# Preparing the prompt's recurrence in the column projections, and loading the sampled attention's first inputs a stage earlier

### What is the reference?

```python
q = (silu(hq) * HGRN_DK ** -0.5)
f = lb + (1.0 - lb) * sigmoid(hf)
o, s_new = gla_scan(q, 1.0 - f, v, log(f), s0, chunk)
o = rmsnorm(o, gnorm) * silu(hg)

def step(s, xs):                       # gla_scan, one chunk
    qc, kc, vc, fc = xs
    cum = cumsum(fc, axis=2)
    decay = exp(where(tri, cum[t] - cum[s], NEG))
    att = einsum('bhtk,bhsk,bhtsk->bhts', qc, kc, decay)
    o = einsum('bhts,bhsv->bhtv', att, vc) + einsum('bhtk,bhkv->bhtv', qc * exp(cum), s)
    last = cum[:, :, -1:, :]
    s = exp(last) * s + einsum('bhsk,bhsv->bhkv', kc * exp(last - cum), vc)
```

### Which lines change?

`columns_rotary` gets eight units of work, half a head each (512 tokens), in rounds 3 to 10. GpSimd loads the unit's forget and query columns from `zT`; ScalarE and VectorE make the decays, keys and queries; GpSimd stores one block for each tile to a new scratch tensor `hp`. The output gates are multiplied by their sigmoid there as well. The loops of this phase are written out. `hgrn_prompt_stage` then loads, for each of eight tiles, one block of `hp` and one of values and gates, and holds only the tile's products; two heads' query scaling goes to GpSimd. A new class `Ahead` has fixed places for the sampled attention's first weights, row numbers and first rows, which are loaded in `prompt_stage`; in `sample_stage` the second half of the weights and the folding of queries move behind the first pieces.

```diff
+HROW = 4 * P + 3 * P // 2 + (HG - 1) * HNS + 1
 def columns_rotary(...):
+    def gpsimd(pool):
+        def load(m):
+            h, half = m // 2, m % 2
+            cols = slice(half * HC, (half + 1) * HC)
+            if half == 0:
+                pool.wait_ge(stored[h % 2], 16 * (HH // 2 + h // 2) + 32)
+            pool.wait_ge(prep_done, m)
+            pool.dma_start(fs, d["zT"][HH + h, :, cols]).then_inc(prep_loaded, 16)
+            pool.dma_start(hq, d["zT"][h, :, cols]).then_inc(prep_loaded, 16)
+        def store(m):
+            h, half = m // 2, m % 2
+            pool.wait_ge(prep_done, m + 1)
+            pool.dma_start(d["hp"][half * TH:(half + 1) * TH, :, h * HROW:(h + 1) * HROW].rearrange("t p n -> p t n"),
+                           block).then_inc(prep_stored, 16)
...
+        for m in range(PREP):
+            if m:
+                store(m - 1)
+            load(m)
...
     def vector(dve):
+        def differences(m):
...
+            dve.wait_ge(f_sigmoid, m + 1)
+            nc.vector.tensor_scalar(key, fs, -1.0, nlbc[:, h:h + 1], ALU.add, ALU.mult).then_inc(key_ready, 1)
+            dve.wait_ge(q_sigmoid, m + 1)
+            step(nc.vector.scalar_tensor_tensor(out=hq, in0=sq, scalar=DK ** -0.5, in1=hq, op0=ALU.mult, op1=ALU.mult))
+            dve.wait_ge(log_ready, m + 1)
+            step(nc.vector.tensor_tensor_scan(cum, reset, fs, 0.0, ALU.mult, ALU.add))
+            dve.wait_ge(prep_stored, 16 * m)
...
+        def factors(m):
+            dve.wait_ge(exps_ready, m + 1)
...
+                                    Rl.unsqueeze(3).broadcast_to([P, TH, HG, HGS]), ALU.mult).then_inc(prep_done, 1)
-        with dve.Fori(0, NT) as i:
+        for i in range(rounds):
             split(i, 0)
+            if 0 <= i - FIRST - 1 < PREP:
+                factors(i - FIRST - 1)
             split(i, 1)
-            rotary(i)
...
+            if 0 <= i - FIRST < PREP:
+                differences(i - FIRST)
+            if i < NT:
+                rotary(i)
...
     def scalar(act):
+        def sigmoids(m):
...
+            act.wait_ge(prep_loaded, 32 * m + 32)
+            nc.scalar.activation(fs, fs, ACT.Sigmoid).then_inc(f_sigmoid, 1)
+            nc.scalar.activation(sq, hq, ACT.Sigmoid).then_inc(q_sigmoid, 1)
...
+        for i in range(rounds):
+            m = i - FIRST
+            if 0 <= m < PREP:
+                sigmoids(m)
+            if m >= PREP - 1:
+                gate_sigmoids(m - PREP + 1)
             evict(i, 0, (0,))
+            if 1 <= i <= NT:
+                keep_keys(i - 1)
+            if 0 <= m < PREP:
+                logs(m)
+            evict(i, 0, (1,))
+            if 0 <= m < PREP:
+                exps(m)
+            evict(i, 0, (2,))
             evict(i, 1)
+            if i < NT:
+                keep_queries(i)
...
+class Ahead:
...
+    def load_weights(self, sp, d):
+        sp.dma_start(self.w1_raw, d["cmp_w1"].rearrange("p (c j n) -> p c j n", c=2, j=16)).then_inc(self.w1_loaded, 16)
...
 def prompt_stage(k, d, res, stash, ident, ahead):
     def sync(sp):
...
+        ahead.load_weights(sp, d)
...
     def gpsimd(pool):
         nc.gpsimd.memset(zero, 0.0).then_inc(zeroed, 1)
+        ahead.number_rows(nc, pool, d)
+        ahead.rows(nc, d, ahead.xc, 0, 0)
...
 def sample_stage(k, d, stash, ident, c0, ahead):
     def sync(sp):
-        sp.dma_start(w1_raw, d["cmp_w1"].rearrange("p (c j n) -> p c j n", c=2, j=16)).then_inc(w1_loaded, 16)
...
     def gpsimd(pool):
-        pool.dma_start(pages.bitcast(I32), d["pages"]).then_inc(pages_loaded, 16)
-        pool.dma_start(lane, d["lane8"]).then_inc(pages_loaded, 16)
...
-        cmp_rows(0, 0)
         cmp_rows(0, 1)
...
 def hgrn_prompt_stage(k, d, ident):
     def sync(sp):
+        for i in range(QT):
+            sp.dma_start(flat(rows[i]), d["hp"][i]).then_inc(loaded[i], 16)
+            sp.dma_start(flat(vg[i]), d["zh"][tile(i), :]).then_inc(loaded[i], 16)
...
+    def gpsimd(pool):
+        for i in range(QT):
+            pool.wait_ge(loaded[i], 32)
+            if i >= 2:
+                pool.wait_ge(att_ready, i - 1)
+            for h in range(2, HH):
+                decayed(nc.gpsimd, i, h).then_inc(qR_pool, 1)
...
     def vector(dve):
+        query(0)
+        query(1)
+        masked(0)
+        masked(1)
+        for i in range(QT):
+            u = i % 2
+            if i + 2 < QT:
+                query(i + 2)
             dve.wait_ge(state_summed, i + 1)
             for h in range(HH):
-                ins = nc.vector.scalar_tensor_tensor(out=S[:, h], in0=S[:, h], scalar=last[:, u, h:h + 1],
+                ins = nc.vector.scalar_tensor_tensor(out=S[:, h], in0=S[:, h], scalar=own[i]["last"][:, h],
                                                      in1=ps[:, 6 + u, h * P:(h + 1) * P], op0=ALU.mult, op1=ALU.add)
             ins.then_inc(S_ready, 1)
             dve.wait_ge(root_ready, i + 1)
...
+            if i + 2 < QT:
+                masked(i + 2)
```

More of the change, by code:

```diff
@@ L479, in project, with recurrence_row @@
             Before(banks_read, None, None, rows_stored))
+def recurrence_row(block):
+    cuts = {}
+    at = 0
+    for name, words in (("ek", P), ("qh", P), ("qe", P), ("kl", P), ("near", 3 * P // 2), ("R", (HG - 1) * HNS), ("last", 1)):
+        cuts[name] = block[:, :, at:at + words]
+        at += words
+    return cuts
 def columns_rotary(k, d, res, hT, wbuf, wsplit, ident, rows_out, before):
@@ L495, in columns_rotary @@
     skv, wkv = k.buf(KVW), k.buf(KVW)
+    TH, PREP, FIRST = QT // 2, 2 * HH, 3
+    HC = TH * P
+    fs, hq, key, cum = (k.buf(HC) for _ in range(4))
+    block, reset = k.buf(TH, HROW), k.buf(HC)
     assert k.low <= SECOND
+    k.low = 2 * KD * TPAD
+    gate, sg = k.buf(TH, 512), k.buf(TH, 512)
     k.low = THIRD
     z = k.buf(2, N, W3)
+    lower, nlbc, Rl = Lower(k, d, "hp"), k.buf(HH), k.buf(TH, HG)
     assert k.low <= k.high
+    sq = cum
+    own = recurrence_row(block)
+    near = own["near"].rearrange("p t (g a s) -> p t g a s", a=3, s=SUB)
     s = lambda what: k.sem(f"cols_{what}")
@@ new lines, in columns_rotary, with gates, load_gates, gate_rows @@
+    tiled = lambda a: a.rearrange("p (t n) -> p t n", t=TH)
+    def gpsimd(pool):
[12 more added lines that the diff above has]
+                           block).then_inc(prep_stored, 16)
+        def gates(half):
+            return d["zh"][half * HC:(half + 1) * HC, 512:1024].rearrange("(t p) n -> p t n", p=P)
+        def load_gates(half):
+            pool.wait_ge(gate_stored, 16 * half)
+            pool.dma_start(gate, gates(half)).then_inc(gate_loaded, 16)
+        def gate_rows(half):
+            pool.wait_ge(gate_sigmoid, half + 1)
+            nc.gpsimd.tensor_tensor(gate, gate, sg, ALU.mult).then_inc(gated, 1)
+            pool.wait_ge(gated, half + 1)
+            pool.dma_start(gates(half), gate).then_inc(gate_stored, 16)
+        pool.wait_ge(stored[0], 32)
+        pool.dma_start(lower.logits, d["lb_logits"].rearrange("p (a h) -> p a h", a=2)).then_inc(lower.loaded, 16)
+        pool.dma_start(reset, d["reset"]).then_inc(reset_loaded, 16)
+        for m in range(PREP):
+            if m:
+                store(m - 1)
+            load(m)
+            if m == PREP - 2:
+                pool.wait_ge(transposed, 2 * NT)
+                pool.wait_ge(kv_stored, 32 * NT + 32)
+                load_gates(0)
+        gate_rows(0)
+        load_gates(1)
+        store(PREP - 1)
+        gate_rows(1)
+        pool.wait_ge(prep_stored, 16 * PREP)
+        pool.wait_ge(gate_stored, 32)
@@ new lines, in factors @@
+        def factors(m):
+            dve.wait_ge(exps_ready, m + 1)
+            halves = key.rearrange("p (t g a s) -> p t g a s", g=HG, a=2, s=SUB)
+            step(nc.vector.tensor_tensor(own["ek"], own["ek"], tiled(key), ALU.mult))
+            for a in range(3):
+                nc.vector.tensor_tensor(near[:, :, :, a], near[:, :, :, a], halves[:, :, :, a // 2], ALU.mult)
+            nc.vector.tensor_tensor(own["qh"], own["qh"], tiled(hq), ALU.mult)
+            nc.vector.tensor_tensor(own["qe"], tiled(hq), tiled(cum), ALU.mult)
+            nc.vector.tensor_copy(own["last"], tiled(cum)[:, :, P - 1:P])
+            nc.vector.tensor_tensor(own["kl"].rearrange("p t (j s) -> p t j s", s=HGS),
+                                    own["ek"].rearrange("p t (j s) -> p t j s", s=HGS),
+                                    Rl.unsqueeze(3).broadcast_to([P, TH, HG, HGS]), ALU.mult).then_inc(prep_done, 1)
@@ L569, in vector @@
+        for i in range(rounds):
             split(i, 0)
+            if 0 <= i - FIRST - 1 < PREP:
+                factors(i - FIRST - 1)
             split(i, 1)
-            rotary(i)
[L572 to L576, removed]
+            if 0 <= i - FIRST < PREP:
+                differences(i - FIRST)
+            if i < NT:
+                rotary(i)
+            if i == NT:
+                nc.vector.memset(res["ckT"], 0.0)
```

(235 more changed lines are left out.)

216 lines of the change are left out of this document (69 added, 147 removed).

### What did one profiled run look like?

The page is one execution under the profiler, slowest core; times in us unless marked ns, Lnnn a source line. Parts: engine busy times, 40 slices in busy tenths (PEclk is TensorE's granted clock), DMA queues, the critical chain, the costliest instruction groups (busy, mean ns, idle before and its releaser), DMA issues.

```text
span 2549.8 us, 33500 instructions
## 1 busy us (share of the span) xinstructions
PE 2165.6 (85%) x12487; PEld 1663.8 (65%) x12487; DVE 1340.9 (53%) x2084; ACT 987.9 (39%) x1260; POOL 250.9 (10%) x225
## 2 busy tenths in 40 slices
PE   7999999977999959999980569899429999999980
PEld 6899999975444427777760546545227888888860
DVE  4220332304666545555546933223429999999965
ACT  3111111101323324444436321124227787777852
POOL 0000000000121221111100010000031111111102
PEclk9999999986999979999995878999659999999995
DMA  4232333343000045634603063422159999999947
GB/s 162 96 140 64 117 137 117 123 145 139 9 8 6 5 143 209 239 154 175 245 11 138 27 196 92 144 83 99 44 218 402 415 409 418 415 413 415 410 167 310
DMA packets 111066, 462.56 MB, mean 181 GB/s; under 512 B 21040, under 2 KB 53729, under 8 KB 91033
## 3 DMA queue, kind: packets, MB, share of 16 engines
q1 hardware_dynamic: 73112, 321.68, 33.0%
q0 software_dynamic: 14752, 93.35, 9.2%
q10 hardware_dynamic: 23104, 46.20, 4.8%
HBM read 389.03 MB, written 79.05 MB: 184 GB/s over the span
## 4 chain that ended last, share of the span: by engine, by line
PE 76%; DVE 8%; PEld 5%; DMA 5%; issue 2%; ACT 2%; POOL 1%; SPq 1%; DVEq 0%; ACTq 0%; POOLq 0%; PEldq 0%
PE ps L250 14%; PE ps L252 14%; PE ps L251 14%; PE ps L2596 5%; PE ps L2521 4%; PE ps L1137 3%; PE ps L1518 3%; PE ps L1119 2%; PEld ps L252 2%; PEld ps L250 2%; PEld ps L251 2%; PE ps L1571 1%; PE ps L3015 1%; DMA arena<-scratch_zT 1%; PE ps L1162 1%
## 5 line engine op out<-in xcount | busy, mean ns | idle before, releaser
L3147 DVE TENSOR_TENSOR e_low<-e_raw,e_high 128x2048 fp32r<-128x2048 f32 x192 | 430.6, 2285 | 57.1 <-ACT e_high L3085 57.1
L3085 ACT ACTIVATE e_high<-e_raw 128x2048 fp32r<-128x2048 f32 x192 | 356.8, 1912 | 18.9 <-ACT arena L3104 18.9
L250 PE MATMUL ps<-e_high,e_x_high 128*128 128x512 f32 x512 | 203.8, 398 | 10.1 <-DVE e_low L3147 7.5
L252 PE MATMUL ps<-e_high,e_x_low 128*128 128x512 f32 x512 | 201.2, 393 | 0.0
L251 PE MATMUL ps<-e_low,e_x_high 128*128 128x512 f32 x512 | 201.0, 393 | 0.0
L250 PE MATMUL ps<-h_high,wc_high 128*128 128x352 f32 x576 | 187.7, 326 | 1.3 <-DVE wc_low L542 1.3
L251 PE MATMUL ps<-h_low,wc_high 128*128 128x352 f32 x576 | 185.9, 323 | 0.0
L252 PE MATMUL ps<-h_high,wc_low 128*128 128x352 f32 x576 | 185.8, 323 | 0.0
L250 PE MATMUL ps<-w_high,h_high 128*128 128x326 f32 (+1 forms) x432 | 149.6, 346 | 10.0 <-DVE w_low L349 5.0
L1201 ACT ACTIVATE arena<-ps 128x1024 f32<-128x1024 f32 x74 | 75.4, 1024 | 209.4 <-PE ps L1122 110.4
L252 PE MATMUL ps<-w_high,h_low 128*128 128x326 f32 (+1 forms) x432 | 148.2, 343 | 0.0
(11 more groups left out here) (527 smaller groups left out, 4386.9 us busy)
## 6 DMA issues: line engine op xcount, KB each, us to landing
e_raw<-in_w_gate SPq DMA_DIRECT2D x32, 2048.0 KB, 10.1
e_raw<-in_w_up SPq DMA_DIRECT2D x32, 2048.0 KB, 9.6
e_raw<-in_w_down SPq DMA_DIRECT2D x32, 2048.0 KB, 10.6
scratch_yb<-arena ACTq DMA_DIRECT2D x32, 512.0 KB, 10.7
scratch_zT<-arena ACTq DMA_DIRECT2D x24, 528.0 KB, 2.7
wc_raw<-in_w_cols SPq DMA_DIRECT2D x24, 512.0 KB, 5.7
arena<-in_x_all SPq DMA_DIRECT2D x18, 512.0 KB, 3.5
scratch_yb<-arena SPq DMA_DIRECT2D x16, 512.0 KB, 5.6
```

What stands on the lines that cost most here:

```text
L250: nc.tensor.matmul(out, ah, bh, start=start, stop=False)
L252: return nc.tensor.matmul(out, al, bh, start=False, stop=stop)
L3085: nc.scalar.activation(high[m][:, c], raw[m][u][:, c], ACT.Copy).then_inc(high_ready[m], 1)
L3147: nc.vector.tensor_tensor(low[m][u][:, c], raw[m][u][:, c], high[m][:, c].bitcast(F32), ALU.subtract).then_inc(split_ready[m], 1)
```

### What were the times without the change?

| | |
|---|---|
| median of three runs | 2550.55 us |
| profiled execution: its own time | 2552.52 us |
| profiled execution: span | 2549.8 us |
| TensorE busy | 2165.6 us (85%) |
| VectorE busy | 1340.9 us (53%) |
| ScalarE busy | 987.9 us (39%) |
| GpSimd busy | 250.9 us (10%) |
| chain that ended last, TensorE's share | 76% |
| chain, VectorE's share | 8% |
| mean granted TensorE clock | 0.915 |

### Did it help?

The edit saved 2.6% of the run time.

The changed kernel takes 2485.5 us (median of four runs, 2478.87 to 2492.3), against 2551.14 us before (the three runs above and the profiled execution): a ratio of 0.9743, 95% interval 0.9714 to 0.9772. Timed once more beside the later experiments it took 2487.89 us against 2553.17 us, again a ratio of 0.9743 (0.9714 to 0.9773). The gain is 65 to 66 us.

The account below looks back on a forecast made before the run. VectorE and ScalarE were taken to hold the recurrence's first 67 us with TensorE idle, and TensorE to be busy throughout column rounds. 2550.5 - 64 (recurrence) - 16 (sampled attention) + 8 (column phase) = 2478 us, range 2458 to 2504.

Parts of the forecast that it names:

- The recurrence's stage: Prompt's recurrence, about 128 us before: 6 us for each of eight tiles plus 16 us, 64 us in all, a gain of 64.
- The column phase: Column phase: TensorE waits a few microseconds in five or six rounds after the slack is used up, 8 us lost.
- The loop that was named: Column phase: load, sigmoids, keys' store, row reload, rotary and factors through GpSimd, ScalarE, VectorE, DMA; near 28 us against 24.
- The added work: Column phase: preparation spread over eight rounds adds some 6 us of VectorE and 5 us of ScalarE to each, which fits.
- The sampled attention: Start of sampled attention: row numbers (7.44 us) and first gather (6.93 us) happen earlier, a gain of 16 us.
- The way to a slower kernel that was thought strongest: Column phase: the loop, table loads included, stretches eight rounds by 11 us each, about 2558 us; slower was given 0.03.

### Why was the prediction right?

The main cause of the gain is that the preparation of the prompt's decays, keys and queries left a stage in which TensorE had nothing to do and went under the column products, which TensorE bounds. The recurrence's stage fell from 127.5 to 71.1 us: 56.4 of the 59.5 us between the two profiled spans. Under the column products the same work can be free: with one load issued ahead of a store there, and the recurrence's output stores issued by ScalarE, that part (from 300 us on) took 257.65 us with the work in it and 257.80 us before, without it. The forecast was 2478 us and the measurement 2485.5. Its three terms, 64 and 16 us gained and 8 us lost, had the right cause, and each was more favourable than what the profiled executions show: 56.4, 14.9 and 13.4.

- **The recurrence's stage was forecast at 64 us, a gain of 64, and took 71.1.** The sum was 6 us for each of eight tiles and 16 us for the first load, the fill and the tail. It counted the loads of 2 MB a tile but not that the output store follows them on SyncE's queue. The first store took 19.67 us to land, and VectorE stood still for 12.64 us in tile 2 until its buffer was free. With the stores alone issued by ScalarE the stage took 61.0 us. That this lies within 3 us of 64 is partly luck: a tile then took 5.0 us and not 6 (seven of them 34.9 us), and the rest of the stage 21 us and not 16.
- **The column phase was forecast to lose 8 us and lost 13.4 (9.9 in a second profiled execution).** The loop that was named, a half head's load (512 tokens of one head), its sigmoids, stores of keys, rotary, factors, exists: a round is 26.94 us where 28 was estimated and 24 was there before. The waits of a few microseconds in five or six rounds came nearly as forecast: TensorE waited 10.8 us, 9.0 of them in five waits for split weights. What had no term is that TensorE was also busy 2.8 us longer, with a granted clock below 1.00 in some of these rounds. The added work was sized too small, though it still fitted: 6 us of VectorE and 5 of ScalarE a round were forecast, and a round has 16.4 and 12.4 us of them instead of 8.0 and 3.9. What was not seen is which link of the loop is too long: the load was issued behind the 1.46 MB store of the half head before, on one queue, and landed in 6.7 us. With the load issued first it landed in 3.0 us, TensorE had no wait left, and the phase ended at 556.1 us, against 557.9 in the kernel before.
- **The sampled attention was forecast to gain 16 us and gained 14.9.** With the early loads alone undone the stage took 415.7 us instead of 402.7 to 403.9, and the whole was 16 to 19 us longer; so 11.8 to 13.0 us are theirs. The stage was then still 3.1 us shorter than before (418.8); what made these 3.1 us was not tested. One wait is new: 2.00 us for the first gather of selected rows, which now is the first transfer that TensorE waits for.
- **The way to a slower kernel that was thought strongest did not come.** It had this loop stretch eight rounds by 11 us each, table loads included. ScalarE is busy only 12.4 us of a round of 27, with three table loads of 1.28 us in it, and the largest of its waits in the column part is for the half head's load (64.6 us in all); the rounds grew by 3 us.
- **Two small terms were not forecast.** The prompt's attention took 2.3 us more and what follows the recurrence 4.0 us less in the profiled executions. Both point the same way in all the profiles of changed kernels (2.3 to 5.3 us more, 1.9 to 4.8 less), but there is one profile of the kernel before, and neither was tested.

### What carries over to other kernels?

Work of engines that wait can be put under a stage that another engine bounds, if it fits there and its results can be stored and loaded again; here it came to cost nothing, with some 16.5 us of VectorE's and 12.8 us of ScalarE's time in a round of 24.6 us, once the load went first. Look first at busy time by stage, not over the whole. Then look at the order of transfers within each DMA queue: a small transfer that someone waits for belongs ahead of a large one that nobody waits for, or on another queue. Both losses of this change, 10 to 15 us in the column phase and 10 us in the recurrence, were of this kind and neither needed any work to be removed.

### What did the runs show of the hardware?

**A queue keeps its order, and the issuing engine matters.** 256 KB took 19.67 us behind loads on SyncE's queue; issued by ScalarE, beside the same loads, the slowest of the stores landed after 9.9 us, and they held VectorE up for 2.0 us in all. The Trainium skill, "DMA: Bandwidth & Descriptors", section "Issuing engines are not separate DMA queues", says that transfers of several engines share the 16 DMA engines and that issuing from several saves only the time of issue. Eight issues of 0.32 us are 2.6 us, and the stage gained 10.1 us when ScalarE issued the stores; where a wait hangs on one transfer the measurement decides. The same page's section "Queues, rings and completion order" has a mechanism that fits both measurements: each queue is consumed in its order, and a DMA engine takes turns between queues.

**A scan took 2.6 times as long beside a GpSimd product.** The scan of 128 x 512, 1.22 or 1.23 us in seven of eight units, took 3.21 us in the one that ran while GpSimd multiplied the gates, and 3.20 or 3.21 us there in the five other profiles of changed kernels. The two rows, VectorE's and GpSimd's:

```profile
535.58 3.21 DVE L656 TENSOR_TENSOR_SCAN arena<-arena 128x512 f32<-128x512 f32 x1 [3.66 <-ACT arena L797]
```

```profile
533.09 4.62 POOL L560 TENSOR_TENSOR arena<-arena 128x2048 f32<-128x2048 f32 x1 [10.24 <-ACT arena L792]
```

The scan ends at 538.79, about 1.1 us after the product's end at 537.71, so it seems to have made next to no progress until then. GpSimd's product was not longer for it: the second one, which met no scan, took 4.62 us too. The Trainium skill, "GPSIMD Engine Reference", section "1. Specifications", says that GpSimd shares its way into SBUF with VectorE, with contention where VectorE reads two operands from SBUF, as this scan does; this row agrees.

**TensorE's clock rose later in the prompt's attention.** In the changed kernel the granted clock was 0.50 (1.2 GHz) until about 651 us, 80 us after the column phase's end, with TensorE busy 7.7 to 10 us of each 10 before it rose:

```profile
631.20:641.20 10.00, 7.69 (x27) 3.39 (x29) 3.99 (x9) 1.02 (x1) 1.04 (x1) 0.50 1.02 419
641.20:651.20 10.00, 10.00 (x54) 7.18 (x53) 4.81 (x9) 0.00 (x0) 0.00 (x0) 0.50 1.01 419
651.20:661.20 10.00, 10.00 (x57) 4.36 (x55) 5.67 (x9) 4.57 (x6) 2.08 (x2) 0.96 0.03 11
```

Before the change it stood at 1.00 from about 70 us after that end on:

```profile
617.80:627.80 10.00, 7.16 (x29) 3.59 (x31) 4.70 (x9) 1.02 (x1) 0.27 (x1) 0.56 1.02 408
627.80:637.80 10.00, 10.00 (x77) 5.68 (x73) 6.08 (x12) 1.97 (x3) 1.80 (x2) 1.00 0.15 59
```

All six profiles of changed kernels show the later rise, also the one with the early loads undone, so the early loads are not the cause; with one trace of the kernel before, the cause stays open.
